# The last stage's weights copied to bf16 in DRAM ahead of their loads, and two buffers for the scan's state

### Which function is being tuned?

```python
def mixer_layer(x, c, ...):
    h = rmsnorm(x, norm_pre) * (1.0 + scale[:, None]) + shift[:, None]
    proj = h @ w_in
    hA, cA, bA, zA, qkv, zB, beta_raw, alpha_raw, gA, gB = jnp.split(proj, offs, axis=-1)
    a_conv, new_buf_a = causal_dwconv(cA * hA, buf_a, conv_a_w)
    yA = ((bA * a_conv) * jax.nn.silu(zA)) @ w_out_a
    ...
    o, S = gated_delta_chunked(q, k, v, beta, g, s0)
    o = rmsnorm(o, onorm_w) * jax.nn.silu(zB...)
    yB = o.reshape(bsz, L, D_V) @ w_out_b
    merged = jax.nn.sigmoid(gA) * yA + jax.nn.sigmoid(gB) * yB
    post = rmsnorm(merged @ w_o, norm_post)
    y = x + gate[:, None] * post
```

### What does the change do?

The program gets bf16 copies of the four weights in DRAM. GpSimd issues 14 copies DRAM to DRAM that convert f32 to bf16, one behind each of the first 14 first taps of branch A's convolution (the last such tap of a unit also issues two of branch A's loads of the next unit, ahead of the copy). The loads of the last stage then read the copies, after a wait for all 14. Besides, the scan's f32 state has two buffers, taken in turn by the heads, so that a head's first update waits for the store of two heads before and not for that of the one before; the plan is told of it, and its order of work may shift. The arena grows by 50 columns.

```diff
@@ plan of the scan
-            yield st("dve", ("scan", u, "S"), 0.35, ("scan", u, "upd"), *([("scan", u - 1, "Sout")] if u and u % (NG * GC) == 0 else []))
+            yield st("dve", ("scan", u, "S"), 0.35, ("scan", u, "upd"), *([("scan", u - NG * GC - 1, "Sout")] if u > NG * GC and u % (NG * GC) == 0 else []))
@@ DRAM
+    gate_h = nc.dram_tensor("w_gate_half", [8, 128, 8 * 256], BF16).ap()
+    out_a_h, out_b_h, o_h = [nc.dram_tensor(f"{n}_half", [2, 128, 8 * 512], BF16).ap() for n in ("w_out_a", "w_out_b", "w_o")]
@@ state
-        S = ar.f32(128); Sbs = [ar.bf16(128), ar.bf16(128)]; yb = ar.bf16(128)
+        Sr = [ar.f32(128), ar.f32(128)]; Sbs = [ar.bf16(128), ar.bf16(128)]; yb = ar.bf16(128)
...
-                        sp.dma_start(out=S_p_d[h], in_=S).then_inc(s_S, 16)
+                        sp.dma_start(out=S_p_d[h], in_=Sr[h % 2]).then_inc(s_S[h % 2], 16)
...
-                                if h:
-                                    dve.wait_ge(s_S, 16 * h)
+                                if h >= 2:
+                                    dve.wait_ge(s_S[h % 2], 16 * (h // 2))
@@ GpSimd
                 def load_gates(i):
-                    g_.dma_start(out=t_gw[:, i * 4:i * 4 + 4, :], in_=w_gate[i * 4:i * 4 + 4].rearrange("f p x -> p f x")).then_inc(s_gw[i], 16)
+                    g_.wait_ge(s_half, 16 * len(halves))
+                    g_.dma_start(out=t_gw[:, i * 4:i * 4 + 4, :], in_=gate_h[i * 4:i * 4 + 4].rearrange("f p x -> p f x")).then_inc(s_gw[i], 16)
...
-                    g_.dma_start(out=t_ring[1 + i], in_=wt3(w_out_b[i])).then_inc(s_wob[i], 16)
+                    g_.dma_start(out=t_ring[1 + i], in_=wt3(out_b_h[i])).then_inc(s_wob[i], 16)
...
+                halves = [(gate_h[f], w_gate[f]) for f in range(8)]
+                for i in range(2):
+                    halves += [(out_a_h[i], w_out_a[i]), (out_b_h[i], w_out_b[i]), (o_h[i], w_o[i])]
...
-                                    g_.dma_start(out=wts[i2][:], in_=wt3(w_out_a[i2])).then_inc(s_woa[i2], 16)
+                                    g_.dma_start(out=wts[i2][:], in_=wt3(out_a_h[i2])).then_inc(s_woa[i2], 16)
...
                             if b and f < 7:
                                 load_a(f + 1, 0, 1)
+                            if v < len(halves):
+                                g_.dma_start(out=halves[v][0], in_=halves[v][1]).then_inc(s_half, 16)
@@ last stage
-                    g_.dma_start(out=wo_b[i], in_=wt3(w_o[i])).then_inc(s_wo2[i], 16)
+                    g_.dma_start(out=wo_b[i], in_=wt3(o_h[i])).then_inc(s_wo2[i], 16)
```

More of the change, by code:

```diff
@@ L462, in build_nc @@
         qkv_s = sb("qkv_s", [128, 3, 8, NS]); qs_s, ks_s, vs_s = [qkv_s[:, j] for j in range(3)]
-        arena_t = sb("arena", [128, 31500])
+        arena_t = sb("arena", [128, 31550])
         B = [psb(f"B{i}", [128, 512]) for i in range(8)]
@@ L474, in col @@
             return t[:, c * 8 + h:c * 8 + h + 1]
-        ar = Arena(arena_t, 31500)
+        ar = Arena(arena_t, 31550)
         xt = [ar.f32(2 * D) for _ in range(8)]
@@ L886, in build_nc @@
         s_xo = [sem(f"xo_out{i}") for i in range(2)]
-        s_S = sem("S_out")
+        s_S = [sem(f"S_out{i}") for i in range(2)]
         JS = (1, 0, 2, 3)
@@ L914, in build_nc @@
         s_gw = [sem(f"gw_in{i}") for i in range(2)]; s_woa = [sem(f"woa_in{i}") for i in range(2)]; s_wob = [sem(f"wob_in{i}") for i in range(2)]
-        s_b0 = sem("block0_in")
+        s_b0 = sem("block0_in"); s_half = sem("weights_half")
         t_gw = arena_t[:, 0:8192].bitcast(BF16).rearrange("p (f x) -> p f x", f=8)
@@ L1035, in _ @@
                         sp.wait_ge(d_s.sem, d_s.at(i * GC + GC - 1, "S"))
-                        sp.dma_start(out=S_p_d[h], in_=S).then_inc(s_S, 16)
-                sp.wait_ge(s_S, 16 * NH)
+                        sp.dma_start(out=S_p_d[h], in_=Sr[h % 2]).then_inc(s_S[h % 2], 16)
                 for i in range(2):
+                    sp.wait_ge(s_S[i], 16 * NH // 2)
                     sp.wait_ge(s_xo[i], 16 * NH * 2)
@@ L1703, in _ @@
                         h, c = i // (NG * GC), i % (NG * GC)
+                        S = Sr[h % 2]
                         if name == "S":
```

### What does the profiler show before the change?

How to read it: one execution, slowest core, us unless ns; L and a number is a source line. 1 busy time by engine, 2 the same in 40 slices (tenths; PEclk the granted TensorE clock), 3 DMA queues, 4 the chain that set the end, 5 groups by cost and what they waited for, 6 DMA issues and landing times. The chain is left out here.

```text
span 1409.7 us, 28857 instructions; the slowest of 8 cores (1403.8 to 1409.7 us)
## 1 busy us (share of the span) xinstructions
PE 1139.6 (81%) x8891; PEld 633.6 (45%) x9032; DVE 791.3 (56%) x1396; ACT 795.3 (56%) x1600; POOL 462.6 (33%) x746
## 2 busy tenths in 40 slices
PE   1355779888778888888898888889974699999997
PEld 1332345444444444554555545555642244444442
DVE  0355477676766685675866868778542112333334
ACT  1451476876987777777666657756552113333332
POOL 2000335244334244434562727554452110111110
PEclk9877999999988988998999989999885798999999
DMA  9940603103103102212312330213269811131114
GB/s 165 229 141 1 120 9 50 24 13 64 19 17 52 27 9 51 37 48 55 85 32 63 65 83 13 71 21 86 75 97 171 246 10 74 60 119 61 60 60 149
DMA packets 58914, 99.78 MB, mean 71 GB/s; under 512 B 12792, under 2 KB 38936, under 8 KB 55184
## 3 DMA queue, kind: packets, MB, share of 16 engines
q0 software_dynamic: 9456, 33.97, 15.6%
q1 hardware_dynamic: 49312, 63.98, 14.5%
HBM read 105.24 MB, written 27.11 MB: 94 GB/s over the span
## 5 line engine op out<-in xcount | busy, mean ns | idle before, releaser
L1283 PE MATMUL ps_B<-sb_hT,sb_wt 128*128 128x512 bf16 x976 | 266.9, 401 | 21.4 <-PEq L525 5.4
L1345 PE MATMUL ps_B<-sb_hT,sb_arena 128*128 128x512 bf16 x974 | 264.0, 395 | 19.3 <-ACT sb_arena L1519 4.3
L63 ACT ACT_TABLE_LOAD x162 | 207.8, 1283 | 72.1 <-PE ps_B L1846 24.9
L1639 DVE SCALAR_TENSOR_TENSOR sb_arena<-sb_arena,sb_vecs 128x1024 f32<-128x1024 f32 x144 | 206.7, 1437 | 28.2 <-POOL sb_arena L1098 24.6
L1589 ACT ACTIVATE sb_arena<-ps_B 128x256 bf16<-128x256 f32 x224 | 87.5, 396 | 113.7 <-PE ps_B L1392 112.7
L1846 PE MATMUL ps_B<-sb_hT,sb_arena 128*128 128x512 bf16 (+1 forms) x627 | 126.9, 342 | 26.6 <-PEq L1000 22.9
L1283 PEld LDWEIGHTS ps_B<-sb_hT,sb_wt 128*128 128x128 bf16 x1024 | 92.7, 101 | 111.9 <-issue 40.1
L1345 PEld LDWEIGHTS ps_B<-sb_hT,sb_arena 128*128 128x128 bf16 x1024 | 90.4, 100 | 98.4 <-issue 30.2
L1901 DVE TENSOR_TENSOR sb_arena<-ps_B,sb_arena 128x512 f32<-128x512 f32 (+1 forms) x66 | 44.8, 678 | 154.8 <-PE ps_B L1846 122.2
L1878 ACT ACTIVATE sb_arena<-ps_B 128x512 bf16<-128x512 f32 (+1 forms) x66 | 38.8, 587 | 129.0 <-PE ps_B L1846 128.8
L1697 DVE CAST_PREDICATED sb_arena<-sb_mkb,ps_B 128x256 bf16<-128x256 uint16 x160 | 69.0, 432 | 69.9 <-PE ps_B L1402 69.2
(11 more groups left out here) (278 smaller groups left out, 2262.0 us busy)
## 6 DMA issues: line engine op xcount, KB each, us to landing
sb_arena<-xp SPq DMA_DIRECT2D x8, 1024.0 KB, 34.9
sb_wt<-w_head POOLq DMA_DIRECT2D x8, 1024.0 KB, 11.0
sb_arena<-w_bra POOLq DMA_DIRECT2D x32, 256.0 KB, 5.3
S_s<-sb_arena SPq DMA_DIRECT2D x8, 1024.0 KB, 5.7
sb_arena<-xp SPq DMA_DIRECT2D x16, 512.0 KB, 4.0
y_p<-sb_arena SPq DMA_DIRECT2D x16, 512.0 KB, 2.9
sb_wt<-ada_w POOLq DMA_DIRECT2D x4, 1024.0 KB, 17.0
za_scratch<-sb_arena SPq DMA_DIRECT2D x32, 128.0 KB, 2.9
```

Source lines behind the costliest of these rows:

```text
L63: self.act.preload_act_table_set(self.SETS[name])
L1283: ins = pe.matmul(out=B[0][:, :], lhsT=wt[:, k, j * 128:(j + 1) * 128], rhs=hT[:, k, t0:t0 + 512], start=(k == 0), stop=(k == 7))
L1345: ins = pe.matmul(out=B[1][:, :], lhsT=wA[:, j, k, :], rhs=hT[:, k, t0:t0 + 512], start=(k == 0), stop=(k == 7))
L1639: d_c[j].up(dve.scalar_tensor_tensor(out=acc, in0=pres[j][:, t:t + HW], scalar=vecs[:, V_CB + t * 24 + ch:V_CB + t * 24 + ch + 1], in1=acc ...
```

### What were the times without the change?

| what | value |
|---|---|
| profiled execution, device time | 1414.63 us |
| its span, slowest core | 1409.7 us |
| spans of the 8 cores | 1403.8 to 1409.7 us |
| PE (TensorE matmul) busy | 1139.6 us, 81% |
| DVE (VectorE), ACT (ScalarE) busy | 56%, 56% |
| HBM read, written | 105.24 MB, 27.11 MB |
| software queue (GpSimd's) | 33.97 MB, 15.6% of 16 DMA engines' span |

### What was predicted before the run?

The prediction took the kernel to be bound by DMA between the heads' stage and the last one. Its sum was 1411.5 - 14.5 (turn freed) + 1.5 (copy traffic), about 1398 us, range 1391 to 1408 us.

### What happened to the run time?

The kernel needs nearly the same time, 0.28% more.

The changed kernel takes 1418.69 us (median of 20 runs) where the kernel before, run beside it, takes 1414.2 us (median of 20): the ratio is 1.0028, with a 95% interval of 1.0015 to 1.0041. The change makes the kernel slower by about 4 us. In some executions the cores of a die run at a lower clock and the time is longer (1540.28 us at worst here); ratios and intervals are of the executions without it, medians of all.

What follows compares the result with a forecast made beforehand.

Steps and rivals of the forecast that it cites:

- the loads from bf16 copies free the turn of the stages by 14 to 15 us: Between heads' and last stage: SyncE's queue runs free, block ends near 1089 us instead of 1103.8, 14 to 15 us gained.
- the reordered plan "may move a few us either way": Heads' stage: the plan, told of the state's second buffer, may shift time a few us either way.
- the copies cost 1 to 2 us by their traffic: Heads' stage: 30 MB of copy traffic over some 750 us, DMA engines mostly 10 to 30% busy, loses 1 to 2 us.
- the way to a slower kernel that was named, 25 us: Copies ahead of branch A's loads stall TensorE 3 to 4 us at 7 units: about 1422 us; chance of slower 0.08.

### Why was the prediction wrong?

**The main cause of the outcome.** The change came out 4 us slower where 13 us less was forecast, and it is one line that turned its sign: the plan was told that the scan need not wait for the store of the head before, and its step-by-step choice then put the work in another order, whose heads' stage ends later. With that line alone put back, everything else of the change kept, the kernel took 1401.95 us against 1413.07 us for the kernel before (ratio 0.9923, interval 0.9896 to 0.9949); with the new order the ratio is 1.0028. The order costs 1.0028 / 0.9923 = 1.011, some 15 us. It needs no copies to do so: with the new order, two state buffers and the weights loaded from f32 the heads' last product ended at 1084.2 us on the median of the 8 cores, against 1070.2 us in a kernel that differs from it in that line alone.

**That the loads from bf16 copies free the turn of the stages by 14 to 15 us: right.** TensorE's idle time between the heads' stage and the last one fell from 22.91 to 8.37 us on the slowest core of each kernel, and from 26.4 to 9.8 us on the median core. With the old order of work in both, a kernel that reads the copies (1401.95 us) is 19 us faster than one that makes them and leaves them unread (1420.93 us).

**That the reordered plan "may move a few us either way": the step that failed most.** The sum gave it nothing, and it moved the end of the heads' stage by 14 to 14.5 us the wrong way. The plan's own time says some 6.5 us (997.45 to 1003.94). The rest came on the chip and was not split up: on core 5, with the weights loaded from f32 in either order, TensorE waited 12.1 us for the scan's state on VectorE where it had waited 5.2 (880 to 1085 us), and in three of four stretches of 20 us its clock was lower. Removing a wait from a plan that chooses step by step did not make this plan shorter; the wait itself was worth nothing (with two buffers and the old order: 1409.94 us against 1409.77).

**That the copies cost 1 to 2 us by their traffic: wrong in size and in kind, and the reason why the change would have brought 11 us and not 13 even in the old order, with a larger gain between the stages.** They cost about 8 us (1420.93 us against 1413.07 with copies that nothing reads, ratio 1.0055), and the same with an eighth of the bytes (ratio 1.0060, interval 1.0034 to 1.0086). No cost of the bytes can be seen; what costs is 14 issues of about 0.55 us on GpSimd, 8 us in all of an engine that is a third busy, and what follows from them. How they come to cost 8 us is shown in part. With the old order, one issue at about 856 us shifts GpSimd against VectorE, a cast of VectorE then takes 3.03 us and not 0.53, and TensorE idles 2.29 us and not 0.64. (No run delayed GpSimd by as much without a DMA.) The Trainium skill's page "SBUF — State Buffer", section "Who interferes with whom", says that GpSimd's only ports to SBUF are a pair that VectorE uses too in its two-port modes, which a cast can enter, and that whichever of the two engines comes second is then blocked for the whole of the other's instruction. The stretched cast, on all 24 cores with copies and on none of 16 without, agrees with it: on core 0 the cast ends without the copies 0.13 us after the one GpSimd product that it started beside (1.27 us long), and with them 0.12 us after the last of three (1.13, 1.09 and 1.03 us). Why the cast missed its turn between those products is open, and no run here shows the port itself.

The stall adds 1.65 us of idle time (2.29 - 0.64), and the clock makes it more. In the 20 us from that cast's start TensorE's granted clock was 1.00, its level of 2.4 GHz, on all 16 cores without copies, and 0.91 on all 24 with them: a part of the time at 1.2 GHz, right behind the idle time. The Trainium skill's page "TensorE: Matmul & The Clock Gate", section "What's actually happening", says that the clock has these two levels and that TensorE's activity decides between them; the row agrees. A second fall, between 880 and 900 us, came on 21 of the 24 (0.66 to 0.83; at 0.66 a stretch of 20 us holds 6.8 us less of full-speed work, (1 - 0.66) x 20) and on none of the 16; it follows some 20 us later, and what set it off was not tested.

This one stall is not all of the 8 us. From the stage's first product to the start of that cast the median core takes 712.2 us with the state's buffers alone, and 716.0, 716.3 and 715.9 us in the three kernels with copies and the old order; from there to the end of the heads' last product it takes 216.3 us, and then 220.0, 221.0 and 222.5. About half of the loss thus comes behind the stall and half ahead of it. On 8 of the 24 cores nothing was lost ahead (712.5 to 712.9 us), and those took 219.5 to 227.8 us from there. The earlier half is time at the lower clock: ahead of the cast, TensorE's clock stood at 1.2 GHz for 95.9 to 99.7 us on every core of the five kernels with the old order that took less than 713 us, and for 102.6 to 113.0 us on every other, which took 715.8 us or more. What set off those stretches was not traced, and the copies are not their only cause: two of the 8 cores of the kernel before, without any copy, took 715.8 and 716.0 us as well, with 106.3 us at the lower clock, and three of its cores took 221 us behind the cast. The copies made it 16 cores of 24, where it had been 2 of 16. Nothing here holds the clock still to tell its share from that of the stalls.

In the changed kernel as it stands, with the new order, the long cast is missing (1.07 us with copies and without), and the copies still move the heads' end by 10.2 us (1094.4 against 1084.2 us); there, too, the clock was lower between 880 and 900 us (0.83 on seven of 8 cores, against 0.97 or 1.00). So the stall is one example of how an issue costs, not the account of the 4 us.

**That branch A's loads, queued behind the copies, might stall TensorE (the way to a slower kernel that was named, 25 us): not seen.** Those loads land in 5.9 us (median) where they took 5.3, and on the changed kernel's slowest core no idle time of TensorE ended with one of them. With copies of an eighth of the bytes in front of them the kernel was no faster (1.0060 against 1.0055).

### What carries over to other kernels?

A plan that is computed ahead is part of the kernel: when a change touches what the plan is told, compare its own end before and after, and time the change with the old order as well, or a gain of 11 us is lost behind a loss of 15. Price an added DMA by what its issue takes from the engine that issues it and by whom that shifts, not only by its bytes. And read a stage's gain at its start and its end: the hole at the turn shrank as forecast, while the stage ahead of it grew.

### What was not expected of the hardware?

- Copying 20 MB of f32 to 10 MB of bf16 in DRAM during the heads' stage showed no cost by its bytes (1.0055 with all of them, 1.0060 with an eighth).
- Behind an added issue of 0.57 us on GpSimd a VectorE cast took 3.03 us in place of 0.53, on 24 cores of 24, and in the 20 us from its start TensorE's clock was 0.91 in place of 1.00, with the same order of work on every engine.
- The same program can run a stage at more or less of the lower clock on different cores: 99.5 us at 1.2 GHz on one core of the kernel before and 106.3 us on another, up to the same cast, and the stage then takes 3.4 us longer.
